# Attention in a two-layer diffusion backbone: sums ahead of second value halves, norm and spread of a finished tile at later steps

## The diff under test

Only the order of `att_order` changes, with one wait on VectorE.

- A group of sums now looks at the blocks whose exponentials are at least two steps old, whether or not their values are done. It is put ahead of a second half, or in a step without values, and never in a step with a first half. The last group of a tile has 2 blocks left in place of up to 6.
- `NORM` goes directly behind a group of sums once 3 or fewer steps are left to it; `NORM`, `ROOT`, `ROOTB` and `LAST` of a tile come 24, 24, 27 and 28 steps after its `TAKE` in place of 19, 20, 22 and 23. By the rules this is `NORM` and `ROOT` at step 7 of the tile after next, `ROOTB` at step 10 and `LAST` at step 11, where they were at steps 2, 3, 5 and 6.
- `MOD` moves from step 9 to step 3, which has no values, and `MODT` from step 13 to step 11.
- `JOIN` and `SPREAD` carry rules that close older tiles first, and VectorE's copy of the output waits for the `JOIN` of two tiles before.

```diff
@@ -123,27 +123,37 @@
 ATT_STEPS0 = len(att_steps(0))
 ATT_TILES0 = len(att_tiles(0))
 LA = 2
-SLOT, S_COST, PV_COST, SUM_COST, TURN_COST = 10, 2, 2, 1, 2
 NE = 12
-SCALE_AT, JOIN_AT, NORM_AT, ROOT_AT, ROOTB_AT, LAST_AT = 14, 15, 19, 20, 22, 23
-SUM_STEPS = 4
+SUM_STEPS, SUM_FROM = 4, 7
+SCALE_AT, JOIN_AT, NORM_AT, ROOT_AT, ROOTB_AT, LAST_AT = 14, 15, 24, 24, 27, 28
 TAPS_AT = (0, 1, 6, 7, 8, 10, 11, 12)
 CTX_TAPS_AT = (1, 4, 8, 13)
 NWA = 3
 MODS0 = 4
 MODS = ((4, 16), (16, 24))
-MOD_AT, MODT_LATER = 9, 4
+MOD_AT, MODT_AT = 3, 11
 P2_AT = ((), (), (), (), (), (0, 1), (2, 3), (4, 5, 6, 7))
 NWP = INW // 256
 
 
 def att_order(l):
 
-    out, fifo, pend, mods, turns, taps, open_sums = [], [], [], MODS[l][0], [], 0, []
+    out, fifo, pend, mods, turns, taps, unsummed = [], [], [], MODS[l][0], [], 0, []
     steps, tiles = att_steps(l), att_tiles(l)
     half, last_half, ctx_taps = [], -9, 0
 
+    def flush(kinds, tn):
+
+        for it in [it for it in pend if it[1][0] in kinds and it[1][1] <= tn]:
+            if it in pend:
+                pend.remove(it)
+                emit(it[1])
+
     def emit(ev):
+        if ev[0] == "JOIN":
+            flush(("NORM", "ROOT", "SPREAD", "ROOTB", "LAST"), ev[1] - 2)
+        if ev[0] == "SPREAD":
+            flush(("LAST",), ev[1] - 1)
         if ev[0] in ("MOD", "MODT", "NORM", "ROOTB"):
 
             for opener, closer in (("NORM", "ROOT"), ("ROOTB", "LAST")):
@@ -153,19 +163,19 @@
         out.append(ev)
 
     def sums(n):
-        tn = open_sums[0][0]
-        now, later = open_sums[:n], open_sums[n:]
-        assert all(st[0] == tn for st in now)
+        now = [f[1] for f in unsummed[:n]]
+        assert all(st[0] == now[0][0] for st in now)
         out.append(("SUM", now))
-        open_sums[:] = later
-        if now[-1][1] == len(tiles[tn][2]) - 1:
-            for it in [it for it in pend if it[1][1] <= tn - 2]:
-                if it in pend:
-                    pend.remove(it)
-                    emit(it[1])
-            out.append(("TAKE", tn))
-            if tn < len(tiles) - 1:
-                pend.extend([at, (what, tn)] for at, what in ((SCALE_AT, "SCALE"), (JOIN_AT, "JOIN"), (NORM_AT, "NORM"), (ROOT_AT, "ROOT"), (ROOTB_AT, "ROOTB"), (LAST_AT, "LAST")))
+        del unsummed[:n]
+        for it in [it for it in pend if it[1][0] == "NORM" and it[0] <= 3][:1]:
+            pend.remove(it)
+            emit(it[1])
+
+    def take(tn):
+        flush(("SCALE", "JOIN"), tn - 2)
+        out.append(("TAKE", tn))
+        if tn < len(tiles) - 1:
+            pend.extend([at, (what, tn)] for at, what in ((SCALE_AT, "SCALE"), (JOIN_AT, "JOIN"), (NORM_AT, "NORM"), (ROOT_AT, "ROOT"), (ROOTB_AT, "ROOTB"), (LAST_AT, "LAST")))
 
     def age():
         for it in pend:
@@ -179,36 +189,41 @@
         tn, ki, kb = st
         out.append(("S", st))
         fifo.append((k, st))
-        cost, ends = S_COST, False
-        if half:
-            out.append(("PVB", list(half)))
-            cost += PV_COST * len(half)
-            open_sums.extend(half)
-            ends = half[-1][1] == len(tiles[half[-1][0]][2]) - 1
-            half, last_half = [], (k if ends else -9)
-        elif fifo and k > last_half + 1:
-            first = fifo[0][1]
-            left = len(tiles[first[0]][2]) - first[1]
-            ready = [f for f in fifo if f[0] <= k - LA and f[1][0] == first[0]]
+        unsummed.append((k, st))
+
+        second, half, first_half = half, [], []
+        if not second and k > last_half + 1:
+            head = fifo[0][1]
+            left = len(tiles[head[0]][2]) - head[1]
+            ready = [f for f in fifo if f[0] <= k - LA and f[1][0] == head[0]]
             n = min(left, 3) if left <= 3 else min(len(ready), 3)
             if n >= 2 and len(ready) >= n:
-                half = [f[1] for f in fifo[:n]]
+                first_half = [f[1] for f in fifo[:n]]
                 del fifo[:n]
-                out.append(("PVA", list(half)))
-                cost += PV_COST * n
-        if ends:
-            sums(len(open_sums))
-        elif open_sums:
-            held = open_sums[0][1] == 0 and tn and ki < 7 and open_sums[0][0] == tn
-            if len(open_sums) >= SUM_STEPS and not held and cost < SLOT - TURN_COST:
-                sums(SUM_STEPS)
-        age()
-        if ki == MOD_AT + MODT_LATER and turns:
+        ends = bool(second) and second[-1][1] == len(tiles[second[-1][0]][2]) - 1
+
+        u0 = unsummed[0][1]
+        nu = len(tiles[u0[0]][2])
+        due = [f for f in unsummed if f[0] <= k - LA and f[1][0] == u0[0]]
+        held = u0[1] == 0 and u0[0] == tn and tn and ki < SUM_FROM
+        if not ends and not held and ki < TB - 1 and len(due) >= SUM_STEPS and not first_half and nu > NCB:
+            sums(SUM_STEPS)
+        if ki == MODT_AT and turns:
             emit(("MODT", turns.pop(0)))
-        if ki == MOD_AT and mods < MODS[l][1]:
+        if ki == MOD_AT and mods < MODS[l][1] and nu > NCB:
             emit(("MOD", mods))
             turns.append(mods)
             mods += 1
+        if second:
+            out.append(("PVB", second))
+            last_half = k if ends else -9
+            if ends:
+                sums(len([f for f in unsummed if f[1][0] == second[0][0]]))
+                take(second[-1][0])
+        if first_half:
+            out.append(("PVA", first_half))
+            half = first_half
+        age()
         if ki in TAPS_AT and taps < len(taps_dve(l)):
             out.append(("TAP", taps))
             taps += 1
@@ -217,12 +232,14 @@
             ctx_taps += 1
     assert not half and fifo
     out.append(("PV", [f[1] for f in fifo]))
-    open_sums.extend(f[1] for f in fifo)
-    sums(len(open_sums))
+    sums(len(unsummed))
+    take(len(tiles) - 1)
     while pend:
-        emit(pend.pop(0)[1])
+        it = pend.pop(0)
+        emit(it[1])
     out.extend(("TAP", n_) for n_ in range(taps, len(taps_dve(l))))
     assert l or ctx_taps == len(TAPS_CTX)
+    assert mods == MODS[l][1] and not turns
     return out
 
 
@@ -1445,6 +1462,8 @@
                     steps = len(att_tiles(l)[arg][2])
                     o, lsum = ps[("O", l, arg)], ps[("L", l, arg)]
                     w.wait_ge(o.filled, o.full)
+                    if n_t >= 2:
+                        w.wait_ge(p_of.sem, p_of.after(n_t - 2))
                     e.tensor_copy(out=Osb[n_t % 2], in_=ps.pair(4)).then_inc(o.emptied, 1)
                     w.wait_ge(t_sum.sem, t_sum.after(sum_no[step_no[(l, arg, steps - 1)]]))
                     if n_t >= 2:
```

## The computation

```python
def diff_attention(q1, q2, k1, k2, v, lam):
    scale = ATTN_QK_DIM ** -0.5
    s1 = jnp.einsum('bhqd,bhkd->bhqk', q1, k1, preferred_element_type=jnp.float32) * scale
    s2 = jnp.einsum('bhqd,bhkd->bhqk', q2, k2, preferred_element_type=jnp.float32) * scale
    p = jax.nn.softmax(s1, axis=-1) - lam * jax.nn.softmax(s2, axis=-1)
    return jnp.einsum('bhqk,bhkv->bhqv', p.astype(v.dtype), v)
...
        o = rms_norm(o_attn, subln_g) * (1.0 - lam_init)
```

## Baseline

| | |
|---|---|
| time, median of 3 runs | 2319.89 us (2318.99 to 2321.17) |
| profiled execution, slowest core | 2318.65 us; its span 2317.1 us |
| spans of the 8 cores | 2303.5 to 2317.1 us |
| granted TensorE clock, mean of each core | 0.972 to 0.980 |
| busy share of the span | PE 92%, PEld 44%, DVE 56%, ACT 45%, POOL 18% |
| exponentials of the attention (ACT L1123) | 580, 236.3 to 571 us (layer 0) and 1396.7 to 1706.5 us (layer 1), mean 1026 ns |

### One profiled run, no edit

How to read it: one execution, slowest core, us unless ns; L and a number is a source line. 1 busy time by engine, 2 the same in 40 slices (tenths; PEclk the granted TensorE clock), 3 DMA queues, 4 the chain that set the end, 5 groups by cost and what they waited for, 6 DMA issues and landing times.

```text
span 2317.1 us, 42449 instructions; the slowest of 8 cores (2303.5 to 2317.1 us)
## 1 busy us (share of the span) xinstructions
PE 2129.3 (92%) x15486; PEld 1027.5 (44%) x15486; DVE 1286.5 (56%) x1677; ACT 1043.3 (45%) x1389; POOL 408.3 (18%) x423
## 2 busy tenths in 40 slices
PE   2699799899999999999996998999989999999996
PEld 1345344444444545545543444444444344444442
DVE  1354688886474434444456435888864544344446
ACT  2354789798573111111142227999974611111124
POOL 1131455552200000000025231222130000000000
PEclk8899899999999999999997999999999999999998
DMA  9600433130812022022052005330026022202203
GB/s 180 150 37 19 92 84 84 48 66 29 235 71 55 1 55 55 1 41 39 4 164 85 1 1 109 83 66 31 29 102 195 14 42 55 50 6 42 41 1 146
DMA packets 27111, 151.07 MB, mean 65 GB/s; under 512 B 4248, under 2 KB 5792, under 8 KB 16544
## 3 DMA queue, kind: packets, MB, share of 16 engines
q0 software_dynamic: 14224, 73.93, 17.7%
q1 hardware_dynamic: 12688, 74.42, 9.0%
HBM read 204.30 MB, written 17.97 MB: 96 GB/s over the span
## 4 chain that ended last, share of the span: by engine, by line
PE 79%; DVE 6%; ACT 5%; issue 4%; DMA 4%; POOL 2%; DVEq 0%; ACTq 0%; SPq 0%; POOLq 0%
PE ps L955 26%; PE ps L971 13%; PE ps L705 10%; PE ps L685 6%; PE ps L932 4%; DMA arena<-xT 4%; PE ps L737 3%; PE ps L633 3%; PE ps L667 3%; ACT arena L1123 2%; PE ps L648 2%; PE ps L755 1%; PE ps L593 1%; PE ps L659 1%; DVE arena L1305 1%
## 5 line engine op out<-in xcount | busy, mean ns | idle before, releaser
L955 PE MATMUL ps<-arena 128*128 128x512 bf16 (+1 forms) x3168 | 661.3, 369 | 17.9 <-ACT arena L1241 10.8
L1123 ACT ACTIVATE arena<-ps 128x1024 bf16<-128x1024 f32 x580 | 555.5, 1026 | 71.7 <-PE ps L685 66.7
L955 PEld LDWEIGHTS ps<-arena 128*128 128x128 bf16 x3168 | 310.8, 98 | 359.2 <-issue 26.5
L1241 ACT ACTIVATE arena<-ps 128x512 f32<-128x512 f32 (+1 forms) x198 | 113.1, 574 | 777.9 <-PE ps L955 767.3
L1545 DVE TENSOR_TENSOR arena<-ps,arena 128x512 bf16<-128x512 f32 (+1 forms) x198 | 130.5, 661 | 493.4 <-PE ps L955 476.4
L705 PE MATMUL ps<-arena 64*128 64x512 bf16 x2296 | 348.0, 387 | 12.0 <-DVE arena L1448 7.0
L971 PE MATMUL ps<-arena 128*128 128x512 bf16 (+1 forms) x1584 | 335.5, 369 | 11.5 <-DVE arena L1561 11.5
L1442 DVE SCALAR_TENSOR_TENSOR arena<-arena,s_vT 128x1024 f32<-128x1024 bf16 x240 | 326.9, 1415 | 0.2
L1561 DVE SCALAR_TENSOR_TENSOR arena<-ps,s_modT,arena 128x512 f32<-128x512 f32 (+1 forms) x432 | 298.1, 718 | 43.3 <-PE ps L971 19.7
L685 PE MATMUL ps<-arena 64*128 64x256 bf16 x2320 | 226.6, 276 | 34.6 <-ACT arena L1123 20.7
L971 PEld LDWEIGHTS ps<-arena 128*128 128x128 bf16 x1584 | 155.2, 98 | 183.2 <-issue 15.9
(11 more groups left out here) (122 smaller groups left out, 1801.0 us busy)
## 6 DMA issues: line engine op xcount, KB each, us to landing
arena<-w_ada POOLq DMA_DIRECT2D x24, 1024.0 KB, 9.3
arena<-w_ffn POOLq DMA_DIRECT2D x24, 1024.0 KB, 15.1
arena<-rcp SPq DMA_DIRECT2D x34, 512.0 KB, 3.8
arena<-xT SPq DMA_DIRECT2D x8, 2048.0 KB, 20.2
arena<-w_in POOLq DMA_DIRECT2D x18, 512.0 KB, 31.8
arena<-w_ffn POOLq DMA_DIRECT2D x12, 768.0 KB, 10.9
arena<-dft SPq DMA_DIRECT2D x6, 1453.5 KB, 12.8
xs<-arena SPq DMA_DIRECT2D x4, 2048.0 KB, 7.1
```

Of the source, the lines that this page charges most:

```text
L955: ins = e.matmul(u.ap[:, 0:W], lhsT=wb[:, k, jj * 128:(jj + 1) * 128], rhs=h2T[:, k, t0:t0 + W], start=(k == 0), stop=(k == KD - 1))
L1123: e.activation(out=Ebufs[n_s % NE], in_=ps.pair(u.bank), func=AF.Exp, scale=0.125).then_inc(u.emptied, 1)
L1241: e.activation(out=sgs[n_u % 2][:, 0:W], in_=u.ap[:, 0:W], func=AF.Silu).then_inc(u.emptied, 1)
```

## Measured

The kernel needs nearly the same time, 0.46% more.

| | before | after |
|---|---|---|
| time, median of five executions | 2320.63 us | 2332.15 us |
| ratio after / before | | 1.0046, 95% interval 1.0028 to 1.0064 |
| span of the profiled run, slowest core | 2317.1 us | 2330.6 us |
| ScalarE idle before its exponentials, released by the scores | 66.7 us | 77.7 us |

The kernel became slower by about 11 us, where 21 us less was forecast.

A forecast was written before the change was run, and what follows sets the result against it. The prediction took ScalarE to set the pace in the attention, its idle time mostly ending with a block of scores. Gains of 27 + 2 less 8 us made 21 us, so 2299 us, range 2287 to 2312.

The forecast's parts named there:

- gain at the tile ends: Attention, tile ends: 0.9 us less ScalarE idle time in each of some 30 ordinary tiles, about 27 us.
- 2 us at the context tiles: Attention, context tiles: the change should give 2 us there.
- 8 us given back by the turns: Attention, step 11: a piece's turn waits for the last product's bank, 0.4 us in each of 20 tiles, 8 us.
- The strongest rival of the forecast: Attention: VectorE falls behind, turn and copy stall TensorE 1.5 us or more in most tiles, about 2328 us; chance 0.07.

## Review

### Why the prediction was wrong

The forecast was 21 us less: 27 us of gain at the tile ends, 2 us at the context tiles, 8 us given back by the turns. Measured was a ratio of 1.0046, about 11 us more. Of the 32 us between them, some 18 us lie in the gain at the tile ends, about 12 us in two things that the forecast had at nothing (the loads, and a piece whose weights have not landed), and the rest in the turn.

**The gain at a tile's end was sized three times too high; this is the first step that failed.** It took 0.9 us for each of some 30 ordinary tiles, as if both idle times of a tile's end (0.67 us behind the last group of sums and the norm, 0.27 us behind the spread) would go. Late tiles of layer 1, which have no modulation piece and no transfer beside them, measure it alone: 19.0 us before, 18.7 us after. Before, ScalarE's idle times in such a tile were these (timeline, its exponentials):

```profile
1637.55 5.79 ACT L1123 ACTIVATE arena<-ps 128x1024 bf16<-128x1024 f32 x6 [0.27 <-PE ps L685]
...
1643.51 3.77 ACT L1123 ACTIVATE arena<-ps 128x1024 bf16<-128x1024 f32 x4 [0.17 <-PE ps L685]
...
1647.44 4.69 ACT L1123 ACTIVATE arena<-ps 128x1024 bf16<-128x1024 f32 x5 [0.17 <-PE ps L685]
...
1652.80 1.02 ACT L1123 ACTIVATE arena<-ps 128x1024 bf16<-128x1024 f32 x1 [0.67 <-PE ps L685]
```

After (PE L772 is the spread, L754 the sums):

```profile
1652.65 1.94 ACT L1140 ACTIVATE arena<-ps 128x1024 bf16<-128x1024 f32 x2 [0.28 <-issue]
...
1657.06 1.16 PE L772 MATMUL ps<-arena,s_cself 128*128 128x128 f32 x8
...
1658.65 9.49 ACT L1140 ACTIVATE arena<-ps 128x1024 bf16<-128x1024 f32 x10 [0.66 <-PE ps L702]
...
1667.49 0.40 PE L754 MATMUL ps<-arena,s_cmat 128*32 128x256 bf16 x8
...
1668.32 3.91 ACT L1140 ACTIVATE arena<-ps 128x1024 bf16<-128x1024 f32 x4 [0.18 <-PE ps L702]
```

The wait behind the last sums did shrink, from 0.67 to 0.18 us, and the two of 0.17 us behind other groups of sums went. The one behind the spread grew from 0.27 to 0.66 us. The trace offers a reason, which no run tried alone: the spread now comes right behind steps 7 to 9, which carry two groups of sums and the norm. The bunch moved more than it dissolved. At 0.3 us for each of some 30 tiles the gain is about 9 us, an estimate, not 27.

The 2 us put at the context tiles, for which no working was given, came out near in sum: between the stores around the first context tile 46.8 us became 42.6, and around the second 49.5 became 50.7.

**The turn behind the last product was seen, and undersized.** VectorE does reach that product only after four taps, and the turn waits for its bank: 15 times, 11.5 us of TensorE's time in all, where the kernel before had no such wait. The forecast had 0.4 us in each of 20 tiles; the waits were 0.8 us in the mean. In layer 1 a tile with a piece takes 19.5 us with the turn at step 11 and mostly 18.7 us with the turn alone moved to step 15, so 0.8 us. With that one move the ratio was 1.0015 (0.9991 to 1.0040) in place of 1.0046 (1.0028 to 1.0064), about 7 us, and about 10 us without a single time of 2343.05 us among the eight. The two intervals overlap, so the times alone do not settle it. The traces do more: the two attention stretches together (first to last exponential of each layer), in the mean over the eight cores, took 636.3 us for 649.2 in the changed kernel, 13 us less. That move also kept most stores of layer 0 clear of the loads, so part of this belongs to the next step.

**The transfers were left out of the forecast altogether; this is the second step that failed.** GpSimd issues the load of a later modulation piece once it comes to its place in the list and TensorE has used a buffer. With the piece at step 9 it went out when the reciprocals of the tile had long made their way through memory: the stores of ordinary tiles waited 1.7 us, a few up to 2.4. With the piece at step 3 it goes out beside the store of the reciprocals: 7.5 to 7.9 us until that store has landed, three times in layer 0, and 5.0 to 5.9 us five times in layer 1. Where the store has just landed, the load that brings the reciprocals back meets it instead: issued 0.05 us ahead of the load of a piece it took 10.6 us, where one in the kernel before took 4.8 us. VectorE, which walks through its list in order, then waits with the scaling, its taps shift, the copy of the next output is late, and TensorE waits for the banks: 21.6 us for 7.0. With only the loads held until the reciprocals are back, the ratio was 1.0004 (0.9993 to 1.0016) in place of 1.0046, about 9 us; VectorE's waits for reciprocals fell from 28.8 to 8.1 us and TensorE's waits for the copy to 15.5 us. What is left of the latter stands mostly behind the two context tiles, and why it grew there stays open. A store of 5 to 6 us costs nothing by itself: tiles of layer 1 with such stores took 18.7 us once the turn stood later. The loss comes from layer 0, and there not from the slow stores alone, since two tiles of 21.0 us have stores of 1.7 and 2.2 us and a late load back, and from the long load of the output weights. The wait that the change put ahead of VectorE's copy is no part of it: in the changed kernel all of VectorE's idle time before that copy ended with TensorE.

The Trainium skill's page "DMA: Bandwidth & Descriptors", section "Queues, rings and completion order", says that a DMA engine takes turns between its queue rows packet by packet. Here the small store was on another queue than the load and yet took up to 7.9 us in place of 1.7; no run here shows whether those turns are the reason.

**The first piece of layer 1 now waits for its weights.** At step 3 of the first tile it is asked for 5 us after its first load was issued at 1404.68 us, and it cannot start before 1415.43 us (timeline of the kernel after):

```profile
1404.68 2.22 POOL L1601 DMA_DIRECT2D arena<-w_ada  x3 [15.70 <-PE ps L665]
...
1415.43 1.04 PE L593 MATMUL ps<-arena,s_sc_bf 128*32 128x128 bf16 x32 [5.91 <-DMA arena<-w_ada]
...
1417.98 1.02 ACT L1140 ACTIVATE arena<-ps 128x1024 bf16<-128x1024 f32 x1 [7.28 <-PE ps L702]
```

From first exponential to first store the changed kernel takes 32.1 us, the one before 29.1: 3 us of the loss, which the forecast had at nothing too. Leaving that tile without a piece, with turn and loads already later, took the time from 2316.97 to 2308.34 us, about 8 us by the ratios (0.9983 to 0.9948), and the tile from 30.4 to 25.2 us. This is more than 3 us, since that tile paid for its piece before the change too.

**The main cause of the measured outcome** is thus that the change moved the turns of the modulation pieces against the tile ends and their loads against the transfers of the reciprocals, which cost more than the new order gained. With the turn later and the loads later the kernel took 2316.97 us, 15 us less than the changed one, and the traces also give 15 us (634.2 us for 649.2 in the two stretches); singly the two cost 7 to 13 us and 8 to 9 us. The unlanded piece adds 3 us. With the turn later, the loads held and that piece left out, the new order kept, the kernel took 2307.25 us, ratio 0.9935 (0.9920 to 0.9950), 15 us under the kernel before. About 4 us of that is the first tile of layer 1 getting shorter than it was before the change, so the new order gained about 11 us, by the traces 8 us. The balance is 15 and 3 less 8 to 11, some 7 to 10 us, against about 11 us measured; each ratio is known to 2 to 6 us either way, so it is good to some microseconds only.

**The other side had been named, with another price.** The strongest rival of the forecast said that VectorE would fall behind and that turn and copy would each stall TensorE, for a total of 2328 us. That is only roughly the way it went. It asked for stalls of 1.5 us or more in most tiles; the turns waited 1.2 us at most, and five waits for the copy reached 1.5 us, of which the kernel before had two. The reason given (fewer gaps per tile) was not the one either: VectorE was late mostly through late reciprocals. So the near total is partly luck. Its chance of 0.07 was too small, since nothing had been read of what the earlier piece starts on the DMA queues.

### What to carry to other kernels

When a step moves, follow its buffer as well as its time: list what becomes free earlier, which transfer that starts, and which short transfer on someone's path is in flight then. Price a rearrangement on a tile that has nothing else in it, and look at what stands in the steps beside the new place; the stall behind the last sums fell by 0.49 us, and the one behind the spread, now next to two groups of sums, grew by 0.39 us. Where several helpers share one bank in rotation, write down for each pair what the second waits for on the slowest queue, here four taps of VectorE.

### What the runs showed of the hardware

- A store of 4 KB that takes 1.7 us to be waited for when alone took 7.5 to 7.9 us with the load of a modulation piece on another queue issued up to 0.5 us ahead of it, and 3.7 to 5.8 us with the load at another place. The 512 KB load that brings the reciprocals back took 10.6 us beside the load of a piece and 4.8 us without.
- Around a wait of 5.9 us on TensorE at the start of layer 1 the granted clock was 0.50 of full speed, the lower of its two levels (1.2 and 2.4 GHz), in the 10 us with the wait and 0.93 in the next 10 us, and the 32 small matmuls of the piece took 1.04 us there for 0.63 us at full clock. Taking such a wait of 5.5 us away, with the piece of that tile, was worth 5 us in the traces (layer 1, mean over the cores, 302.6 us for 307.9) and about 8 us by the ratios, so it is not settled whether the lost clock cost more than the wait itself.
